# When the pages, keys and values of a paged attention are fetched, and by which queues

**Profile.** How to read it: one execution, slowest core, us unless ns; L and a number is a source line. 1 busy time by engine, 2 the same in 40 slices (tenths; PEclk the granted TensorE clock), 3 DMA queues, 4 the chain that set the end, 5 groups by cost and what they waited for, 6 DMA issues and landing times. The chain is left out here.

```text
span 4396.4 us, 83683 instructions
## 1 busy us (share of the span) xinstructions
PE 3804.6 (87%) x34068; PEld 3371.7 (77%) x34068; DVE 1645.6 (37%) x2510; ACT 1207.5 (27%) x1997; POOL 885.3 (20%) x720
## 2 busy tenths in 40 slices
PE   8788997699979936987999887999888979849999
PEld 7753785599978726877999856999876468639999
DVE  3586002233330275434332584332366700113332
ACT  3354112133210211222331243331234511113321
POOL 0334000033210012213331001332031410003330
PEclk9779998799989957988999998999987989969999
DMA  4201554422322110011222301223330056452222
GB/s 148 111 3 40 193 191 161 152 86 91 99 74 72 53 42 25 3 55 60 91 94 92 83 31 53 91 91 97 111 138 5 1 188 195 157 178 82 91 97 85
DMA packets 177115, 407.89 MB, mean 93 GB/s; under 512 B 38674, under 2 KB 95092, under 8 KB 175724
## 3 DMA queue, kind: packets, MB, share of 16 engines
q1 hardware_dynamic: 158388, 375.65, 25.7%
q10 hardware_dynamic: 13824, 16.78, 1.2%
q0 software_dynamic: 4672, 12.18, 0.8%
HBM read 387.89 MB, written 33.39 MB: 96 GB/s over the span
## 5 line engine op out<-in xcount | busy, mean ns | idle before, releaser
L252 PE MATMUL acc<-h_hi,ffn_w_lo 128*128 128x260 f32 x2816 | 800.1, 284 | 23.0 <-DVE ffn_w_lo L236 23.0
L252 PE MATMUL acc<-h_lo,ffn_w_hi 128*128 128x260 f32 x2816 | 802.9, 285 | 0.0
L252 PE MATMUL acc<-h_hi,ffn_w_hi 128*128 128x260 f32 x2816 | 799.1, 284 | 0.0
L231 ACT ACTIVATE ffn_w_hi<-ffn_w_raw 128x1024 fp32r<-128x1024 f32 (+1 forms) x240 | 275.1, 1146 | 1032.1 <-PE acc L252 1032.1
L252 PEld LDWEIGHTS acc<-h_hi,ffn_w_lo 128*128 128x128 f32 x2816 | 536.4, 190 | 25.6 <-DVE ffn_w_lo L236 25.6
L252 PEld LDWEIGHTS acc<-h_hi,ffn_w_hi 128*128 128x128 f32 x2816 | 535.3, 190 | 0.0
L252 PEld LDWEIGHTS acc<-h_lo,ffn_w_hi 128*128 128x128 f32 x2816 | 533.5, 189 | 0.0
L2536 PE MATMUL bh<-pages,cmp_w 128*128 128x256 f32 x2048 | 459.1, 384 | 47.8 <-DMA pages<-in_cache_kT 47.8
L236 DVE TENSOR_TENSOR ffn_w_lo<-ffn_w_raw,ffn_w_hi 128x1024 fp32r<-128x1024 f32 (+1 forms) x240 | 347.7, 1449 | 408.1 <-ACT ffn_w_hi L231 408.1
L2536 PEld LDWEIGHTS bh<-pages,cmp_w 128*128 128x128 f32 x2048 | 388.3, 192 | 110.5 <-DMA pages<-in_cache_kT 48.7
L252 PE MATMUL acc<-gu_lo,ffn_w_hi 128*128 128x260 f32 x1408 | 399.3, 284 | 0.0
(11 more groups left out here) (481 smaller groups left out, 6807.5 us busy)
## 6 DMA issues: line engine op xcount, KB each, us to landing
pages<-in_cache_kT SPq DMA_DIRECT2D x240, 384.0 KB, 3.8
ffn_w_raw<-in_w_gu SPq DMA_DIRECT2D x176, 512.0 KB, 3.4
ffn_w_raw<-in_w_down SPq DMA_DIRECT2D x64, 704.0 KB, 4.0
out_win_sample<-in_cache_win SPq DMA_DIRECT2D x2, 8176.0 KB
w<-in_rwkv_rkv SPq DMA_DIRECT2D x24, 512.0 KB, 3.2
conv_w_raw<-in_conv_w SPq DMA_DIRECT2D x24, 512.0 KB, 3.4
oT<-in_nsa_w_in SPq DMA_DIRECT2D x8, 1304.0 KB, 6.3
nsa_w_raw<-in_nsa_w_in SPq DMA_DIRECT2D x8, 1304.0 KB
```

Of the source, the lines that this page charges most:

```text
L231: act.activation(self.hi[u][:, 0:kn, 0:width], self.raw[u][:, 0:kn, 0:width], ACT.Copy).then_inc(self.hi_ready.sem, 1)
L252: mm = pe.matmul(out[:, a, 0:HALF], w[u][:, k, :], h[:, k0 + k, cols], start=(first and k == 0 and i == 0), stop=(last and k == kn - 1 and ...
```

**Starting point.**

| | before |
| --- | --- |
| time, median of 3 runs | 4404.5 us (4402.3 to 4407.4) |
| span of the profiled execution | 4396.4 us |
| PE busy | 3804.6 us (87%) |
| DVE, ACT, POOL busy | 37%, 27%, 20% |
| DMA engines busy, granted clock: prompt attention of layer 0 (180 to 440 us) | 0.08, 0.84 |
| the same: score stage of layer 0 (440 to 740 us) | 0.54, 0.95 |
| the same: value stage and after (740 to 900 us) | 0.47, 0.78 |

**Reference program.**

```python
past_cmp = cache[j, page_table, :, :2]            # 16 pages of each sample
kc, vc = compress(concat([past_cmp, rows[:, :, :2]]), cmp_pe, cmp_w1, cmp_w2, k_norm[0])
p_cmp = masked_softmax(q_nope @ kc)               # compressed branch, o_cmp = p_cmp @ vc
top, idx = lax.top_k(p_cmp @ cmp_to_sel, 16)      # blocks of 64 tokens
kv_past = cache[j, page, off, slots 2 and 3]      # keys and values of the chosen blocks
o_sel = masked_softmax(q_rope @ k_sel) @ v_sel
o_win = masked_softmax(q_rope @ k_win) @ v_win    # the last 512 tokens, win_buf
o = g0 * o_cmp + g1 * o_sel + g2 * o_win
```

**Change tried.** The projection's memory (13,040 floats a partition) becomes a tile that outlives the prompt stages. In compressed attention ScalarE copies the values and gates that causal attention still reads out of it; in causal attention SyncE fetches the page table and then sample 0's pages into it. When the score stage has used it up for the last time (sample 6), SyncE fetches the window keys and sample 1's page values into it, during sample 7. ScalarE fetches no pages in the score stage any more. In the value stage SyncE, which took all 16 pages of samples 1 and 2 and half of the later ones, takes the first half of samples 2 to 7; GpSimd's queue takes the second half of samples 2 to 4, with semaphores of its own, and ScalarE's that of samples 5 to 7. There are still five value buffers. The function `page_loader` issues the pages as before.

```diff
...
@@ -2132,6 +2133,8 @@
         @block.scalar
         def _(act):
+            act.activation(vals, proj[:, 0:NT, V_SLC:V_SLC + 2 * KVW], ACT.Copy)
+            act.activation(gates[:], proj[:, 0:NT, GATE_COL:PROJ], ACT.Copy)
             for t in range(NT):
                 act.wait_ge(*at("smax", t + 1))
                 act.activation(pc[:, t], pc[:, t], ACT.Exp).then_inc(sg["exp"].sem, 1)
...
@@ -2248,6 +2251,9 @@
         @block.sync
         def _(sync):
             sync.dma_start(diag[:], io["c_causal"]).then_inc(in_.sem, 16)
+            sync.dma_start(pt[:], io["page_table"]).then_inc(pt_in.sem, 16)
+            sync.wait_ge(pt_in.sem, pt_in.at(16))
+            page_loader(pt, io["cache_kT"][j], pages0, pg_in, 0, 0, NPAGE)(sync)
         @block.tensor
         def _(pe):
@@ -2285,8 +2291,8 @@
                         pe.wait_ge(*at("o_done", u // 2 - 1))
                     v, x = vcz[:, g, :], pcT[u // 2 % 2]
                 else:
-                    at_v = (V_SLC, V_WIN)[br] + g * HD
-                    v, x = proj[:, b, at_v:at_v + HD], prT[n % NPT]
+                    at_v = KVW * br + g * HD
+                    v, x = vals[:, b, at_v:at_v + HD], prT[n % NPT]
                 for e in range(2):
                     mm = pe.matmul(bo[64 * e:64 * e + 64, u // 2 % 2, 0:256], v, x[:, 256 * e:256 * e + 256],
                                    start=(b < 0), stop=(br == 1 and b == t))
...
@@ -2463,17 +2470,21 @@
         @block.sync
         def _(sync):
-            sync.dma_start(pt[:], io["page_table"]).then_inc(pt_in.sem, 16)
-            sync.wait_ge(pt_in.sem, pt_in.at(16))
-            for b in range(NB):
+            for b in range(1, NB):
                 if b >= 2:
                     sync.wait_ge(*at("h", 4 * (b - 1)))
                     sync.wait_ge(*at("sc", b - 1))
-                load_pages(sync, b, 0, NPAGE // 2 if b == 0 else NPAGE)
-            sync.dma_start(wV0[:], io["cache_wv"][j, 0]).then_inc(v0_in.sem, 16)
-            page_loader(pt, io["cache_v"][j], V0, v0_in, 0, 0, NPAGE)(sync)
+                load_pages(sync, b, 0, NPAGE)
+            sync.dma_start(wV0[:], io["cache_wv"][j, 0]).then_inc(v_in[0].sem, 16)
+            page_loader(pt, io["cache_v"][j], V[0], v_in[0], 0, 0, NPAGE)(sync)
+            sync.wait_ge(*at("h", 4 * (NB - 1)))
+            sync.wait_ge(*at("sc", NB - 1))
+            for b in range(NB):
+                sync.dma_start(wk[:, b], io["cache_wkT"][j, b].rearrange("p g t n -> p g (t n)")).then_inc(wk_in.sem, 16)
+            page_loader(pt, io["cache_v"][j], V[1], v_in[1], 1, 0, NPAGE)(sync)
         @block.gpsimd
         def _(pool):
@@ -2574,8 +2585,6 @@
                 act.activation(Sc[:, :].rearrange("p (g b n) -> p g b n", g=NG, b=NB)[:, :, b, :],
                                bc[0:NC_S, 0:NH].rearrange("p (g n) -> p g n", g=NG), ACT.Copy).then_inc(sg["c_done"].sem, 1)
-            act.wait_ge(pt_in.sem, pt_in.at(16))
-            load_pages(act, 0, NPAGE // 2, NPAGE)
             for b in range(NB):
                 for q in range(4):
                     s, gp = q // 2, q % 2
...
@@ -2637,16 +2645,16 @@
              "wT", "wT_act", "wT_dve", "cmp", "pv", "taken", "out", "turned", "o_done")
     sg = {n: core.sig("nsv_" + n) for n in names}
     wk_in, before_in = core.sig("nsv_wk_in", pool_dma=True), core.sig("nsv_before_in", pool_dma=True)
-    NVS = len(V) + 3
+    NVS = len(V) + 2
     v_in = [core.sig(f"nsv_v_in{u}", pool_dma=True) for u in range(NVS)]
+    v_in_pool = {u: core.sig(f"nsv_v_in_pool{u}", pool_dma=True) for u in range(2, NVS)}
     pt, q, gate = local.pt, local.q, local.gate
     with ExitStack() as inner:
         sb, ps = tiles(core, inner)
         V = V + [sb(f"V{u}", [P, NPAGE, KVW]) for u in range(len(V), NVS - 1)]
         wV = wV + [sb(f"wV{u}", [P, NWT, KVW]) for u in range(len(wV), NVS - 1)]
-        wk = sb("wk", [P, NB, 2, NWT * P])
-        wkf = wk[:].rearrange("p b g n -> p (b g n)")
+        wkf = wk.rearrange("p b g n -> p (b g n)")
         V.append(wkf[:, NK * P:NK * P + NPAGE * KVW].rearrange("p (k n) -> p k n", n=KVW))
         wV.append(wkf[:, NK * P + NPAGE * KVW:NK * P + NK * KVW].rearrange("p (k n) -> p k n", n=KVW))
         pc, pT = sb("pc", [P, NC_S]), sb("pT", [NC_S, 2, P])
@@ -2677,9 +2685,13 @@
             return (2 * (b // 2) + window) * HD
-        def load_values(eng, b, first, end):
-            page_loader(pt, io["cache_v"][j], V[b % NVS], v_in[b % NVS], b, first, end)(eng)
+        def values_landed(b):
+            return 16 * sum(1 + (NPAGE // 2 if i in v_in_pool else NPAGE) for i in range(b % NVS, b + 1, NVS))
+        def load_values(eng, b, first, end, landed):
+            page_loader(pt, io["cache_v"][j], V[b % NVS], landed, b, first, end)(eng)
         @block.sync
         def _(sync):
@@ -2691,14 +2703,17 @@
                     sync.wait_ge(*at("pv", b - NVS + 1))
                 sync.dma_start(wV[b % NVS][:], io["cache_wv"][j, b]).then_inc(v_in[b % NVS].sem, 16)
-                load_values(sync, b, 0, NPAGE if b < 3 else NPAGE // 2)
+                if b > 1:
+                    load_values(sync, b, 0, NPAGE // 2, v_in[b % NVS])
         @block.gpsimd
         def _(pool):
             pool.dma_start(before[:], io["c_before"]).then_inc(before_in.sem, 16)
-            for b in range(NB):
-                pool.dma_start(wk[:, b], io["cache_wkT"][j, b].rearrange("p g t n -> p g (t n)")).then_inc(wk_in.sem, 16)
+            for b in range(2, NVS):
+                if b == NVS - 1:
+                    pool.wait_ge(*at("win"))
+                load_values(pool, b, NPAGE // 2, NPAGE, v_in_pool[b])
         @block.scalar
         def _(act):
@@ -2723,10 +2738,9 @@
                 act.wait_ge(*at("wT", i + 1))
                 act.activation(probT[:, 4 * i:4 * i + 4, :].rearrange("p k n -> p (k n)"), bank[:, 3 + i, :], ACT.Copy
                                ).then_inc(sg["wT_act"].sem, 1)
-            for b in range(3, NB):
-                if b >= NVS:
-                    act.wait_ge(*at("pv", b - NVS + 1))
-                load_values(act, b, NPAGE // 2, NPAGE)
+            for b in range(NVS, NB):
+                act.wait_ge(*at("pv", b - NVS + 1))
+                load_values(act, b, NPAGE // 2, NPAGE, v_in[b % NVS])
             act.wait_ge(*at("turned"))
             act.activation(o[:, :], bank[:, 3, 0:P], ACT.Copy).then_inc(sg["o_done"].sem, 1)
@@ -2772,7 +2786,9 @@
                 u = b % NVS
                 if b >= 2:
                     pe.wait_ge(*at("taken", b - 1))
-                pe.wait_ge(v_in[u].sem, v_in[u].at(16 * (NPAGE + 1) * (b // NVS + 1)))
+                if b in v_in_pool:
+                    pe.wait_ge(v_in_pool[b].sem, v_in_pool[b].at(8 * NPAGE))
+                pe.wait_ge(v_in[u].sem, v_in[u].at(values_landed(b)))
                 for k in range(NK):
                     if b == 0 and k % 4 == 0:
                         pe.wait_ge(*at("wT_dve" if k // 4 % 2 else "wT_act", k // 8 + 1))
...
@@ -2946,40 +2964,50 @@
+        oT, pt = sb("oT", [P, KC, SEQ]), sb("pt", [1, NB * NPAGE], I32)
+        room = sb("proj_pages", [P, (NT + 1) * PROJ])
+        proj = room[:].rearrange("p (t n) -> p t n", n=PROJ)
+        pages0 = room[:, 0:NPAGE * PGW].rearrange("p (k n) -> p k n", k=NPAGE)
-            proj = sbp("proj", [P, NT + 1, PROJ])
+            gates = sbp("gates", [P, NT, 3 * NH])
+            vals = hflat[:, NT * NH * NC_P:NT * NH * NC_P + NT * 2 * KVW].rearrange("p (t n) -> p t n", t=NT)
-                nsa_attend_compressed(core, proj, qnT, kcT, pc)
-            nsa_attend_causal(core, proj, qrT, kT, pc, vc, oT)
-        V = [core.hT[:].rearrange("p k t -> p (k t)")[:, 0:NPAGE * KVW].rearrange("p (k n) -> p k n", k=NPAGE),
-             w1[:].rearrange("p s i n -> p (s i n)").rearrange("p (k n) -> p k n", k=NPAGE)]
-        wV = [sb("wV0", [P, NWT, KVW])]
-        nsa_sample_scores(core, j, w1, w2, bias, g0, qblk, qz, Sc, vcs, prob, kn, vn, local, V[0], wV[0])
-        nsa_sample_attend(core, j, qz, Sc, vcs, prob, kn, vn, local, V, wV, o)
+                nsa_attend_compressed(core, proj, qnT, kcT, pc, vals, gates)
+            nsa_attend_causal(core, j, vals, gates, qrT, kT, pc, vc, oT, pt, pages0)
+        with ExitStack() as sample:
+            wk = room[:, 0:NB * 2 * NWT * P].rearrange("p (b g n) -> p b g n", b=NB, g=2)
+            V = [core.hT[:].rearrange("p k t -> p (k t)")[:, 0:NPAGE * KVW].rearrange("p (k n) -> p k n", k=NPAGE),
+                 room[:, NB * 2 * NWT * P:NB * 2 * NWT * P + NPAGE * KVW].rearrange("p (k n) -> p k n", k=NPAGE),
+                 w1[:].rearrange("p s i n -> p (s i n)").rearrange("p (k n) -> p k n", k=NPAGE)]
+            wV = [sb("wV0", [P, NWT, KVW])]
+            nsa_sample_scores(core, j, w1, w2, bias, g0, qblk, qz, Sc, vcs, prob, kn, vn, local, pages0, V, wV[0], wk)
+            nsa_sample_attend(core, j, qz, Sc, vcs, prob, kn, vn, local, V, wV, wk, o)
```

(57 more changed lines are left out.)

**Effect.** Run time went down by 2.6%.

| | before | after |
| --- | --- | --- |
| time, median of 4 runs | 4403.8 us (4402.3 to 4407.4) | 4293.0 us (4282.2 to 4295.7) |
| ratio, 95% interval | | 0.9742 (0.9728 to 0.9755) |
| span of the profiled execution | 4396.4 us | 4289.8 us |
| compressed attention's first product to the value stage's: layer 0, layer 3 | 502.3, 501.3 us | 478.6, 477.1 us |
| value stage's first product to the output product's first: layer 0, layer 3 | 114.0, 118.0 us | 83.2, 84.5 us |

What follows compares the result with a forecast made beforehand. It took TensorE's page wait opening the score stage and SyncE's gapless issue queue ending the value stage as bounds: 22 + 29 = 51 us a layer, 102 for two, 4404.5 - 102 = 4302 us, range 4288 to 4328.

Steps and rivals of the forecast that it cites:

- The score stage's wait: Score stage opening, each attention layer: sample 0's pages fetched during causal attention remove 22 of TensorE's 23.6 us idle.
- warmer matmuls: At the stage's start: warmer matmuls would add a few us to the gain; not in the sum.
- The value stage: Value stage, each layer: it ends with SyncE's issue queue; 24 fewer pages at 1.22 us take 29 us off.
- All four pieces: Score stage and value stage in each of two layers: 22 and 29 us off a layer.
- The wait for the window keys earns nothing by itself: Value stage: the 12.4 us wait for window keys lies beneath SyncE's queue, so removing it alone gains nothing.
- What was put at nothing: ScalarE's copies fall into its wait for VectorE; moved value and key fetches fit under sample 7's products; other stages stay.
- GpSimd as the danger: Value stage: over 5.3 us a page on GpSimd would give about 4418 us; chance of slower 0.03.

**Why the prediction was right, and where its sizes were off.**

The main cause, shown: the value stage ended with SyncE's queue of issues, and the change took 24 of 72 pages off that queue; that made the stage 30.8 and 33.5 us shorter in the two layers. The output product began 15.6 to 16.0 us after the queue's last issue, before the change and after it. With 16 of the pages put back on the queue (sample 1's values fetched late) the kernel lost 41 us, with the other 8 put back (GpSimd's queue not used) 20 us: 61 us together, where the two layers' queues had shortened by 64. The second cause: sample 0's pages are there when the score stage opens; fetched late again, they cost 48 us. The three undoings, each good to about 9 us, add up to 109 us of the 114 that the ratio 0.9742 makes of 4403.8.

Point by point:

- The score stage's wait, forecast at 22 us a layer. It was 24: the stage opens 0.8 us after causal attention and not 2, and the stage itself, from its first product to the value stage's, took 1.7 us less in layer 0 (276.4 in place of 278.1). That is the "warmer matmuls" of the forecast: in its first 35 us the granted clock was 0.95 when TensorE had stood idle for 23.6 us before, and 1.00 now. Causal attention pays some 1.2 us for the 6.3 MB that arrive beside it (175.9 us, against 174.7 with them fetched late).
- The value stage, forecast as 24 pages at 1.22 us, 29 us a layer. The mechanism held; the price of a page was read too low. It was read as 19.6 us over 16 pages, but those 19.58 us run from the start of the first issue to the end of the last, so they hold 15 steps from page to page and one issue of 0.35 us: (19.58 - 0.35) / 15 = 1.28 us. The queue of that layer shortened from 98.4 to 67.6 us, 1.28 us for each page taken off. In layer 3 the step was longer: 16 pages had taken 21.64 us before the change, 1.42 us a step by the same reading, and the queue shortened from 102.0 to 68.5 us, 1.40 us a page.
- All four pieces came out larger than forecast, so no errors cancelled: 2 and 4 us in the value stages and 2 each in the score stages, 10 us, where the median came out 9 us below the forecast.
- "The wait for the window keys earns nothing by itself". As read from the kernel before, where SyncE found the fifth buffer free when it came to it, that is so. In the changed kernel SyncE comes to that buffer 23 us into the stage; with the keys fetched late it stood there 7.7 us and the kernel lost 13 us. The wait of TensorE itself (14.2 us in that run) is still not what is paid. So the early keys are needed because the queue got shorter: a wait beneath the path rose to it. Their 13 us are therefore no fourth part of the sum above.
- What was put at nothing stayed there: from compressed attention's first product to causal attention's it is 25.5 us with ScalarE's copies and without them, and TensorE waits neither for the keys nor for sample 1's values that were moved under sample 7's products.
- GpSimd as the danger: at over 5.3 us a page the kernel would have been slower. It took 1.39 us from one page to the next (24 pages in 32.5 us), the register read from the table included, and ran beside SyncE.
- The Trainium skill, in "DMA: Bandwidth & Descriptors", section "Issuing engines are not separate DMA queues", says that issuing from several engines saves only the issuing sequencer's time, which it calls usually small beside the transfer. The runs agree with the first half and not with the second: a 128 KB page with its place read from a table took 1.3 to 1.4 us of the queue, against 2.9 to 4.0 us from issue to landing (medians in the changed kernel), and that was the stage's limit.

What bounds the stage next is close. With each half sample of values fetched by one transfer in place of eight, TensorE waited for no values, yet the value stages fell only from 83.2 and 84.5 to 77.3 and 78.9 us, where 63 to 68 had been expected: TensorE then stood still for 21.5 us in layer 0, after about every 128 products. With the bytes cut besides, the standstills summed to 14.7 us and the stages to 66.1 and 66.7 us.

**What to carry to other kernels.**

Where many transfers are issued back to back, read the queue's timeline: if it has no gap and the last consumer starts just after its last issue, a page is worth its step in the queue (here 1.3 to 1.4 us for 128 KB), not the time of its bytes, and work is won by moving issues to an earlier stage or another queue. Read the step from start to start: a row of 16 issues holds 15 of them. Count what comes off the busiest queue, not what the new queue carries: a third queue with 24 pages was worth 8. And when the busiest queue gets shorter, look again at what it used to find ready, a buffer above all: fetching the window keys early was worth 13 us only because of that.

**What the runs showed of the hardware that was not expected.**

TensorE stands still after about every 128 small products (each with its weight load, so 256 instructions) in a stage where it runs through straight code. With each half sample of values fetched by one transfer it did so nine times in layer 0: up to 4.9 us each with the DMA engines busy all the time, and at most 1.9 us each with the bytes cut and the DMA engines 0.21 busy or less.

The times and the size fit a fetch of instructions in pieces. The profile's instruction queue moves 2.79 MB in 170 packets, 16.4 KB each. In the traces of these two runs and of the changed kernel, both layers, each of the 50 standstills named "issue" in this stage ends 1.2 to 1.6 us after the end of such a packet. With few bytes the packet starts 0.4 to 1.3 us before TensorE stops; in the four longest standstills beside the full traffic it starts 1.4 to 2.6 us after. The packet itself takes 0.9 to 1.4 us in both runs, so what came later beside the traffic is its start. Why it does not start earlier stays open, and no record names the engine that a packet is for: that these are TensorE's instructions is inferred from the times and the size.

The Trainium skill, "Runtime: NRT & Kernel Launch", section "Instruction fetch mechanics", has the same piece, 256 instructions in 16 KiB by a DMA queue of the sequencer's own, and calls the cost mostly hidden. If the standstills are this fetch, it was not hidden here, for products of 64 columns of which 128 take 1.99 us in the changed kernel, and it grew with the values' traffic.
